# Two transformer blocks on one core: a shorter norm chain and weight splits in other places and on another engine

**Profiler page.** One profiled execution on the slowest core, in us unless ns is written; L12 is line 12 of the kernel. 1 busy time (PEld: TensorE's weight loads), 2 busy tenths in 40 slices (PEclk: granted clock), 3 DMA queues, 4 the chain that ended last, 5 costly groups with the idle time before them and its releaser, 6 DMA issues.

```text
span 1316.1 us, 18714 instructions
## 1 busy us (share of the span) xinstructions
PE 1246.2 (95%) x7425; PEld 1069.1 (81%) x7425; DVE 786.2 (60%) x1242; ACT 655.0 (50%) x1025; POOL 85.6 (7%) x134
## 2 busy tenths in 40 slices
PE   7999999997999999999998999999799779999997
PEld 7999998585777799988786998887576467998875
DVE  5565554377666756544667665537676447665455
ACT  6454434454554645443655554435465436554434
POOL 3000001031000000000100000001003210000000
PEclk9999999898999999999999999999898789999999
DMA  8675555262334647655755555647453226556542
GB/s 233 180 235 164 186 180 150 82 195 80 97 121 154 205 138 231 194 181 162 237 179 172 188 184 179 214 151 206 144 193 109 83 64 208 177 172 206 185 141 81
DMA packets 112615, 218.52 MB, mean 166 GB/s; under 512 B 7314, under 2 KB 12450, under 8 KB 112400
## 3 DMA queue, kind: packets, MB, share of 16 engines
q1 hardware_dynamic: 111248, 214.62, 51.6%
q0 software_dynamic: 1280, 2.71, 1.4%
HBM read 216.22 MB, written 1.08 MB: 165 GB/s over the span
## 4 chain that ended last, share of the span: by engine, by line
PE 79%; DVE 9%; ACT 5%; issue 3%; DMA 2%; POOL 1%; DVEq 0%; POOLq 0%; SPq 0%; ACTq 0%
PE bank L1728 25%; PE bank L1730 25%; PE bank L1729 25%; DVE weights_lo L2013 3%; PE bank L1739 2%; ACT weights_hi L1844 2%; ACT prob L1985 1%; ACT prob L1918 1%; DMA weights_raw<-in_ple_w_proj 1%; ACT squares L1863 1%; PE bank L1818 1%; DVE h L2071 1%; DVE row L2031 1%; DVE prob L2341 1%; DMA h<-in_x 0%
## 5 line engine op out<-in xcount | busy, mean ns | idle before, releaser
L2013 DVE TENSOR_TENSOR weights_lo<-weights_raw,weights_hi 128x1024 fp32r<-128x1024 f32 (+1 forms) x396 | 468.4, 1198 | 327.2 <-ACT weights_hi L1844 326.2
L1844 ACT ACTIVATE weights_hi<-weights_raw 128x1024 fp32r<-128x1024 f32 (+1 forms) x396 | 402.3, 1033 | 320.6 <-PE bank L1730 284.8
L1728 PE MATMUL bank<-x_t_hi,weights_hi 128*128 128x256 f32 (+1 forms) x1088 | 309.8, 285 | 1.8 <-DVE weights_lo L2013 1.8
L1730 PE MATMUL bank<-x_t_hi,weights_lo 128*128 128x256 f32 (+1 forms) x1088 | 307.6, 283 | 0.0
L1729 PE MATMUL bank<-x_t_lo,weights_hi 128*128 128x256 f32 (+1 forms) x1088 | 307.2, 282 | 0.0
L1728 PE MATMUL bank<-weights_hi,x_t_hi 128*128 128x512 f32 (+3 forms) x584 | 242.6, 415 | 24.0 <-DVE weights_lo L2013 17.3
L1729 PE MATMUL bank<-weights_lo,x_t_hi 128*128 128x512 f32 (+3 forms) x584 | 232.5, 398 | 0.0
L1730 PE MATMUL bank<-weights_hi,x_t_lo 128*128 128x512 f32 (+3 forms) x584 | 231.0, 396 | 0.0
L1728 PEld LDWEIGHTS bank<-x_t_hi,weights_hi 128*128 128x128 f32 x1088 | 205.4, 189 | 2.7 <-DVE weights_lo L2013 2.2
L1729 PEld LDWEIGHTS bank<-x_t_lo,weights_hi 128*128 128x128 f32 x1088 | 205.8, 189 | 0.1
L1730 PEld LDWEIGHTS bank<-x_t_hi,weights_lo 128*128 128x128 f32 x1088 | 205.2, 189 | 0.0
(11 more groups left out here) (300 smaller groups left out, 1320.4 us busy)
## 6 DMA issues: line engine op xcount, KB each, us to landing
weights_raw<-in_ffn_w_in SPq DMA_DIRECT2D x80, 512.0 KB, 4.6
weights_raw<-in_f_w_up SPq DMA_DIRECT2D x64, 512.0 KB, 4.2
weights_raw<-in_f_w_down SPq DMA_DIRECT2D x64, 512.0 KB, 4.7
weights_raw<-in_ffn_w_out SPq DMA_DIRECT2D x44, 512.0 KB, 4.6
weights_raw<-in_w_in SPq DMA_DIRECT2D x32, 512.0 KB, 3.8
weights_raw<-in_b_w_qkv SPq DMA_DIRECT2D x24, 512.0 KB, 4.7
weights_raw<-in_a_w_in SPq DMA_DIRECT2D x16, 512.0 KB, 5.1
weights_raw<-in_ple_w_gate SPq DMA_DIRECT2D x16, 512.0 KB, 4.4
```

Source lines behind the costliest of these rows:

```text
L1728: pe.matmul(it.to, sh, mh, start=it.first and i == 0, stop=False)
L1730: last = pe.matmul(it.to, sl, mh, start=False, stop=it.last and end)
L1844: act.activation(it.hi, it.source, ACT.Copy).then_inc(signal["split.act"], 1)
L2013: dve.tensor_tensor(it.lo, it.source, it.hi.bitcast(F32), ALU.subtract).then_inc(signal["split.dve"], 1)
```

**Timings so far.**

| | us |
|---|---|
| median of 3 runs (1311.89 to 1313.71) | 1313.42 |
| the profiled execution | 1317.88 |
| its span | 1316.1 |
| TensorE busy | 1246.2 (95%) |
| VectorE busy | 786.2 (60%) |
| ScalarE busy | 655.0 (50%) |
| GpSimd busy | 85.6 (7%) |
| mean granted TensorE clock | 0.976 of full speed |

**Modification.** In a post norm the first of the two scalings gets an item of its own, `first_mean`, in the first half's part; the second half's part has the second scaling alone, and `gained` of that part stands behind it (in ple, where the rows lie in SBUF, `gained` of either part stands in front and waits for the rows and not for the square). In front of tile 1's last square, between stages, `get_ahead` lets one more piece be split by ScalarE and VectorE. Behind that chain's scaling, `hand_on` writes a split whose subtraction GpSimd does, behind its power, and from there on splits are limited to 1 piece beyond the last begun one (2 where `late` is set) until `find_scale` of tile 1. `find_scale` is put off to 8 units for tile 0 and 7 for tile 1 (8 where `late` is set) instead of 5 and 6 (6 and 7), in a queue of its own. Where `late` is set, the row products of tile 0 come two units later. The products and the loads wait for the engine that made the split.

```diff
@@ queue of what is put off
-    later, chores, ticks, done = deque(), deque(), [0], [0]
+    later, scales_later, chores, ticks, done = deque(), deque(), deque(), [0], [0]
...
@@ load_next, split_next, advance
-                         freed=(splits[n - RAW_SLOTS].on("dve"),) if n >= RAW_SLOTS else ()))
+                         freed=(splits[n - RAW_SLOTS].mark,) if n >= RAW_SLOTS else ()))
...
+    def split_next(engine="dve"):
...
-            if between_stages[0] and len(splits) >= begun[0] + 2:
+            if between_stages[0] and len(splits) >= begun[0] + ahead[0]:
                 break
...
+    ahead, afterwards = [2], [1]
+
+    def get_ahead():
+        if between_stages[0]:
+            ahead[0] = 3
+            advance()
+
+    def hand_on():
+        if between_stages[0]:
+            if len(splits) < min(len(released) + SPLIT_SLOTS, len(stream)):
+                split_next("pool")
+            ahead[0] = afterwards[0]
+
+    def stage_ends(late=0):
         between_stages[0] = True
+        ahead[0], afterwards[0] = 2, 2 if late else 1
@@ pre_norm
+        elif late:
+            defer(lambda: scaled_rows(0), 2)
+            defer(lambda: scaled_rows(1), 2)
...
-        defer(find_scale, (6 if t == 1 else 5) + late)
+        defer(find_scale, 8 - t + t * late, scales_later)
@@ post_norm_part
+        both = parts.setdefault(t, [])
+        if both and t == 1:
+            get_ahead()
+        tmp, freed = temps.take()
...
         ss, a = square_sum(source, mark)
+        if bank is None:
+            v = gained(mark)
+        if not both:
+            m0 = stat()
+            add("first_mean", to=m0, source=ss, ready=(a,))
+        else:
+            r = stat()
+            p, _ = rsqrt_of_first(r, both[0][3], (ss, a))
+            if t == 1:
+                hand_on()
         if bank is not None:
+            v = gained(a)
@@ VectorE and GpSimd programs
+        def first_mean(it):
+            on.wait_all(it.ready)
+            dve.tensor_scalar(it.to, it.source, 1.0 / D, EPS, ALU.mult, ALU.add).then_inc(signal["first_mean.dve"], 1)
...
+        def split(it):
+            if it.engine == "pool":
+                on.wait_ge(signal["split.act"], it.n + 1)
+                pool.tensor_tensor(it.lo, it.source, it.hi.bitcast(F32), ALU.subtract).then_inc(signal["split.pool"], 1)
```

More of the change, by code:

```diff
@@ L201 @@
     "load": (), "gain": (), "fetch": (), "store": (), "region": (),
-    "split": ("act", "dve"), "product": ("pe",), "turn": ("pe", "act", "dve"), "lift": ("pe", "act"),
-    "square": ("act",), "rsqrt": ("dve", "pool"), "rows": ("dve",), "gained": ("dve",),
+    "split": ("act", "dve", "pool"), "product": ("pe",), "turn": ("pe", "act", "dve"), "lift": ("pe", "act"),
+    "square": ("act",), "rsqrt": ("dve", "pool"), "first_mean": ("dve",), "rows": ("dve",), "gained": ("dve",),
     "add_normed": ("dve",), "add_half": ("dve",), "add_whole": ("dve",), "glu_gate": ("act",), "glu_up": ("dve",),
@@ L277, in two_blocks, with defer @@
     row_free = {t: () for t in ALL_TILES}
-    later, chores, ticks, done = deque(), deque(), [0], [0]
-    def defer(fn, units=3):
-        later.append([units, fn])
+    later, scales_later, chores, ticks, done = deque(), deque(), deque(), [0], [0]
+    def defer(fn, units=3, line=None):
+        (later if line is None else line).append([units, fn])
     def chore():
@@ L294, in tick @@
         done[0] -= COLS
[L295 to L298, removed]
+        for line in (later, scales_later):
+            for item in line:
+                item[0] -= 1
+            while line and line[0][0] <= 0:
+                line.popleft()[1]()
         ticks[0] += 1
@@ L304, in flush @@
     def flush():
-        while later:
-            later.popleft()[1]()
+        for line in (later, scales_later):
+            while line:
+                line.popleft()[1]()
     loads, splits, released = [], [], []
@@ L436, in go @@
             advance()
-            item = add("product", split=splits[b.at[j]].on("dve"), bank_freed=freed, first=j == 0, last=j == b.pieces - 1,
+            item = add("product", split=splits[b.at[j]].mark, bank_freed=freed, first=j == 0, last=j == b.pieces - 1,
                        to=held[b, t][0:n, 0:b.n],
@@ L486, in products_by_feature @@
                     cols = slice(f * P, (f + 1) * P)
-                    item = add("product", split=splits[b.at[j]].on("dve"), bank_freed=freed if j == i == 0 else (),
+                    item = add("product", split=splits[b.at[j]].mark, bank_freed=freed if j == i == 0 else (),
                                first=j == i == 0, last=j == b.pieces - 1 and i == per - 1,
@@ L512, in rsqrt_of_halves, with rsqrt_of_first @@
         return item.on("pool"), (m, item.on("dve"))
+    def rsqrt_of_first(o, m0, last):
+        m = stat()
+        item = add("rsqrt", sums=[last], n_means=order.count["first_mean"], m0=m0, m=m, to=o, half=minus_half[:, 0:1])
+        return item.on("pool"), (m, item.on("dve"))
     def settle(t, half):
@@ L531, in pre_norm @@
         if t == 0:
-            stage_ends()
+            stage_ends(late)
         def scaled_rows(half):
@@ L602, in post_norm_part, with gained @@
     def post_norm_part(t, half, source, mark, bank, gain, then):
-        ss, a = square_sum(source, mark)
-        tmp, freed = temps.take()
-        v = add("gained", to=tmp[:, 0:COLS], source=source, gain=gain.ap(P, half * COLS, COLS),
-                ready=(a, gain.mark()), freed=freed).on("dve")
+        both = parts.setdefault(t, [])
+        if both and t == 1:
+            get_ahead()
+        tmp, freed = temps.take()
+        def gained(*ready):
+            v = add("gained", to=tmp[:, 0:COLS], source=source, gain=gain.ap(P, half * COLS, COLS),
+                    ready=(*ready, gain.mark()), freed=freed).on("dve")
+            if bank is not None:
+                banks.give(bank, v)
+            if both:
+                gain.done(v)
+            return v
+        ss, a = square_sum(source, mark)
+        if bank is None:
[8 more added lines that the diff above has]
+                hand_on()
         if bank is not None:
-            banks.give(bank, v)
-        parts.setdefault(t, []).append((half, tmp, v, (ss, a)))
-        if len(parts[t]) < 2:
+            v = gained(a)
+        if not both:
+            both.append((half, tmp, v, m0))
             return
[L613 to L617, removed]
+        both = sorted([parts.pop(t)[0][0:3], (half, tmp, v)], key=lambda x: x[0])
         def add_to_h(half):
-            _, tmp, v, _ = both[half]
+            _, tmp, v = both[half]
             done = add("add_normed", to=h[t][:, HALVES[half]], part=tmp[:, 0:COLS], scale=r, ready=(p, v)).on("dve")
@@ L2011, in split @@
         def split(it):
-            on.wait_ge(signal["split.act"], it.n + 1)
-            dve.tensor_tensor(it.lo, it.source, it.hi.bitcast(F32), ALU.subtract).then_inc(signal["split.dve"], 1)
+            if it.engine == "dve":
+                on.wait_ge(signal["split.act"], it.n + 1)
+                dve.tensor_tensor(it.lo, it.source, it.hi.bitcast(F32), ALU.subtract).then_inc(signal["split.dve"], 1)
         def turn(it):
@@ L2019, in rsqrt @@
         def rsqrt(it):
[L2020 to L2024, removed]
+            if len(it.sums) == 2:
+                ss0, ready0 = it.sums[0]
+                on.wait_all([ready0])
+                on.step(dve.tensor_scalar(it.m0, ss0, 1.0 / D, it.eps, ALU.mult, ALU.add))
+                on.settle()
+            else:
+                on.wait_ge(signal["first_mean.dve"], it.n_means)
+            ss1, ready1 = it.sums[-1]
             on.wait_all([ready1])
             dve.tensor_scalar(it.m, ss1, 1.0 / D, it.m0, ALU.mult, ALU.add).then_inc(signal["rsqrt.dve"], 1)
+        def first_mean(it):
+            on.wait_all(it.ready)
+            dve.tensor_scalar(it.to, it.source, 1.0 / D, EPS, ALU.mult, ALU.add).then_inc(signal["first_mean.dve"], 1)
         def rows(it):
@@ L2365, in norm_heads @@
             dve.tensor_tensor(it.to, it.to, it.gain, ALU.mult).then_inc(signal["norm_heads.dve"], 1)
-        work = {"split": split, "turn": turn, "rsqrt": rsqrt, "rows": rows, "turn_columns": turn_columns,
+        work = {"split": split, "turn": turn, "rsqrt": rsqrt, "first_mean": first_mean, "rows": rows, "turn_columns": turn_columns,
                 "columns_split": columns_split, "diagonals": diagonals, "gate_silu": gate_silu, "residual": residual,
@@ L2443, in normalise @@
             pool.tensor_copy(it.meta, it.meta_prob).then_inc(signal["normalise.pool"], 1)
-        work = {"identity": identity, "masks": masks, "table_ones": table_ones, "fetch": fetch, "rsqrt": rsqrt,
+        work = {"identity": identity, "masks": masks, "table_ones": table_ones, "fetch": fetch, "split": split, "rsqrt": rsqrt,
                 "normalise": normalise, "diff_join": diff_join,
```

7 lines of the change are left out of this document (4 added, 3 removed).

**Effect.** The kernel now needs 0.65% less time.

The changed kernel takes 1304.15 us (median of 4 runs, 1303.03 to 1305.4) against 1312.66 us of the kernel before in the same job (4 runs): a ratio of 0.9935, 95% interval 0.9918 to 0.9952, so 8.5 us faster. Its profiled execution took 1305.26 us with a span of 1303.5 us at a mean granted clock of 0.983.

What follows compares the result with a forecast made beforehand. TensorE works nearly always; the gain lay in its stops at stage boundaries, before the third weight piece. Terms 1.2 + 0.2 + 2.5 + 0.9 + 2.1 + 0.8 + 0.6 = 8.3 us off 1313.42 gave 1305.1, own range 1300 to 1309.5.

Steps and rivals of the forecast that it cites:

- The shorter chain: Last norm chain of a place: first scaling and gained leave the path, 0.79 us less, gained nearly hidden beside GpSimd's power.
- F: ple 1, the run's end: nothing runs beside the chain, so its 0.8 us is gained whole.
- The third piece: Split ahead of the last square at five places: TensorE's wait for piece 3 goes, tile 1's turn is next in line.
- A: End of gmlp_out: TensorE's stops fall from 3.3 to 2.1 us, gain 1.2 us.
- D: End of attn_out: TensorE's stops fall from 2.7 to 1.5 + 0.3 us, gain 0.9 us.
- B: End of mlp_out 0: stops fall from 2.7 to 1.6 us, but ple's first gate comes late; gain 0.2 us.
- GpSimd's split: Fourth piece at five places: takes 2.37 us, priced whole in the chain, one behind the other with VectorE's add and row product.
- E: End of mlp_out 1: 0.6 us from shorter stops, 1.5 us from no low clock behind them; gain 2.1 us.
- Side by side: Rival: GpSimd's split and VectorE run beside each other, gaining 16.6 us, so 1296.8 us; chance 0.15.
- C: End of ple 0: stops 7.8 us against 8.0, gain 2.5 us (0 to 6) from the clock.
- ffn2_out: End of ffn2_out: the moved find_scale's squares come behind the region's wait, between 0 and 0.2 us lost; 0 taken.
- mix_out: At mix_out: the two squares no longer delay the last residual add, the 0.61 us wait goes; gain 0.6 us.

Runs made afterwards that it cites:

- e10: e3 with gained and the first scaling put back between the last square and the last scaling, so only the order remains changed; 1311.30 us.
- e7: Changed kernel with GpSimd's split done twice, one behind the other, at all five places; 1316.16 us.
- e1: Changed kernel with the fourth piece split by VectorE behind the first half's row product, instead of by GpSimd ahead of the add; 1297.17 us.
- e2: Changed kernel with the fourth piece split by VectorE in the very place where GpSimd's split stood; 1300.31 us.
- e5: e1 with tile 0's find_scale back at 5 units, ahead of tile 1's last chain, at mlp_out 0 alone; 1299.20 us.
- e8: e1 with the row products of tile 0 not put off at ple 0; 1297.18 us.
- e3: Changed kernel with get_ahead and hand_on emptied: no piece split ahead of the last square, none by GpSimd, limit stays at 2 pieces; 1305.58 us.
- e4: Changed kernel with tile 0's find_scale back at its old time and queue, ahead of tile 1's last chain; 1303.95 us.
- e9: Changed kernel with hand_on emptied: third piece still split ahead, no split by GpSimd, limit stays at 3 pieces; 1310.31 us.

**Why the prediction was right, step by step.**

**The shorter chain** was sized at 0.8 us where nothing lies beside it. F measured 0.70 in every run that has it and none in e10.

**The third piece.** The wait for piece 3 went, and the turn was the next one late, as named. The stops at A were put at 2.1 (measured 1.73 + 0.25), at D at 1.8 (1.22 + 0.55), at B at 1.6 (1.06 + 0.34, ahead of the gate).

**GpSimd's split.** 2.37 us by the width law of the earlier trace rows, measured 2.36 to 2.41 at the three places where it came first; at B and E it came 0.1 us behind the start of an add and took 2.89. And one behind the other, not side by side: e7 shows the price again (12.0 us for five more), e1 and e2 what the place gives without it. The Trainium skill (SBUF — State Buffer, "Who interferes with whom") says that whichever of the two comes first has the shared port for its whole instruction, and that a VectorE instruction with at most one input in SBUF, outside the modes that use both ports, doesn't take part. Both agree with the trace: the add ended 0.55 us behind the split's end, which leaves little of its own 0.75 to have been done inside, and at attn_out `x_t_lo`, which reads a bank, ran inside the split at full speed while the add behind it did not (changed kernel, GpSimd and VectorE):

```profile
1081.91 2.41 POOL L2476 TENSOR_TENSOR weights_lo<-weights_raw,weights_hi 128x1024 fp32r<-128x1024 f32 x1
1081.97 0.69 DVE L2067 TENSOR_TENSOR x_t_lo<-bank,x_t_hi 128x512 fp32r<-128x512 f32 x1
1082.58 2.29 DVE L2128 SCALAR_TENSOR_TENSOR h<-temp,stats,h 128x512 f32<-128x512 f32 x1
```

At gmlp_out the add lost 2.12 us (2.87 less 0.75) of 2.32 us beside the split, 91%. So 2.12 us entered the chain, about midway between the 1.85 and 2.37 us that I had set against each other; I took 2.37, 0.25 us a place too much. "Side by side" falls with this.

**B.** Forecast: the power behind GpSimd's DMA issues, the gate at 903.85. In the changed kernel (GpSimd, and VectorE's gate) the split comes 0.12 us behind the start of an add and pays for it, then come the issues, then the power:

```profile
890.04 2.89 POOL L2476 TENSOR_TENSOR weights_lo<-weights_raw,weights_hi 128x1024 fp32r<-128x1024 f32 x1 [0.15 <-ACT weights_hi L1893]
892.87 0.74 POOL L2471 DMA_DIRECT2D p_rows<-in_p  x1
...
898.00 0.57 POOL L2480 TENSOR_TENSOR stats<-stats,minus_half 128x1 f32<-128x1 f32 x1
898.70 0.75 DVE L2302 SCALAR_TENSOR_TENSOR temp<-bank,stats,gains 128x512 f32<-128x512 f32 x1 [1.68 <-POOL stats L2480]
```

TensorE has come out of B 5.38 us ahead of before, and 898.70 + 5.38 is 904.08, the very time of the earlier trace rows. The 0.2 was -0.1. e5 took this cause away: B gained 2.5 there, against 0.9 in e8.

**E.** The low clock behind it is gone, as forecast (granted clock third from the end; the earlier trace rows had 0.57):

```profile
1272.00:1276.00 4.00, 3.66 (x19) 2.72 (x18) 3.29 (x6) 3.33 (x5) 0.54 (x1) 1.00 0.78 259
```

The gain is 2.8 for 2.1: stops of 1.63 us against 2.76, 1.1 less where I had 0.6, and the remaining 1.7 where I had counted 1.5 for the clock.

**C, right in size, wrong in make-up.** I had stops of 7.8 us against 8.0 and put the gain on the clock. The stops are 6.4 (2.31 + 1.98 + 2.10), so 1.6 of the 2.4 came from them, and the clock was low behind the new stops too:

```profile
920.00:924.00 4.00, 3.31 (x11) 2.63 (x12) 3.72 (x5) 0.60 (x1) 0.00 (x0) 0.62 0.17 65
...
936.00:940.00 4.00, 3.49 (x11) 2.86 (x12) 2.19 (x3) 1.18 (x2) 0.78 (x1) 0.75 0.50 164
```

e10 shows that the order alone gives C 2.5 us, and there the stops give only 0.5 of it (2.80 + 4.68 = 7.5 us against 8.0); the granted clock over 930 to 950, by 5 us, was 1.00, 0.51, 0.81 and 1.00 against 0.72, 0.84, 0.50 and 0.91 before. By e3 the chain adds 0.8, and the two new splits take 0.9 away. What in the order does it is not settled: by e8's median it isn't the put-off rows, by its figure for C some of it may be.

**Terms that were mis-sized.** ffn2_out was priced at nothing and lost 0.5; e4 shows that this is the price of tile 0's moved `find_scale`. mix_out gained 0.8 for 0.6. A gained 1.9 for 1.2: by its waits 1.3, and 0.6 stands in no wait that the trace shows. By place the errors partly cancel: the eight terms sum to 9.5 in the trace for 8.3, against 8.5 by the medians. That the total came so close is in part luck; what the runs bear out are the steps behind A, B, D, E and F.

**What the prediction did not see** is the split by parts: order 2.2 us, chain 5.7, the two new splits 1.4 (by the medians of e10, e3 and the changed kernel; the interval of the first is 0.3 to 4.2 us, and the last can't be told from nothing). It priced GpSimd's split at 2.37 us in five chains and did not go on to ask what the kernel would be with that split elsewhere: 7.0 us faster with VectorE doing it behind the row product (e1). GpSimd's split at that later place was not run, so how much of the 7.0 is the engine and how much the place is known only from e2 (VectorE in GpSimd's place, 3.8 us).

**What to carry to other kernels.**

An idle engine is no free place for work if its instruction holds up the chain that is being shortened, as GpSimd's split did with VectorE's instructions on two SBUF inputs: put it beside instructions that read PSUM (`gained` and `x_t_lo` ran there at their normal length), or behind the chain, and price it as if it stood in the chain when it can't. A piece of work split ahead is worth what the queue behind it lets through: of e9, e3 and e1, the same early split was worth less than nothing, or 8 us, by where the next splits stood. Compare places by the same instruction in both traces; the difference of two spans carries clock noise of unrelated stretches.

**What was not expected of the hardware.**

- The granted clock of a stretch with the same instructions differs between executions: 0.83 and 0.66 in the two windows shown for the kernel before, 1.00 and 0.83 for the changed kernel, 1.00 and 1.00 in run e1. There TensorE was 7.2 us ahead of the profile of before by 410 us, with nothing changed up to there. Nor does the same stop always bring the same clock: behind the 2 us wait at B it fell to 0.5 in e1 and e2 and stayed at 1.00 in the changed kernel and e8.
- GpSimd's subtraction kept to the width law of rows at an eighth and a quarter of its width, 2.39 us for 2.37, so writing fp32r shows no extra cost.
- GpSimd's power over one column per row, 0.55 us, took 1.46 us when it was issued 0.17 us behind the start of a VectorE split of 1.22 us (run e9 at 709.33): it ended 0.41 us behind the split, so even the smallest instruction waited out the other's.
